# X's units with h's high and low parts side by side in 512 columns, the halves added on VectorE

### What does this kernel compute?

```python
h = rms_norm(x, mix_norm_g[layer])
proj = h @ w_in[layer]                      # 256 x 1024 by 1024 x 2560
xr, yg, q, k, v = jnp.split(proj, splits, axis=-1)
xr = causal_depthwise_conv(xr, lru_conv_w[layer], lru_conv_b[layer])   # 4 taps
y_lru = rg_lru(xr, w_a, b_a, w_i, b_i, lam) * jax.nn.gelu(yg)
...
mixed = jnp.concatenate([rms_norm(y_lru, g1), rms_norm(y_attn, g2)], axis=-1)
x = x + mixed @ w_out[layer]
```

### What does the change do?

The x units no longer use the three products of 256 columns per chunk of 128 rows. `x_unit` multiplies the weight's high part by h's high and low parts as 512 columns, which fill the whole bank, and the weight's low part by h's high part into the first half. The two halves have to be added: ScalarE copies the second half to `gate_i` (`x_out`), VectorE adds it to the first half into `gate_r` (`x_join`), and both steps of the convolution read `gate_r` in SBUF instead of the bank. The new steps are put into the queues of ScalarE and VectorE between the old ones, and `conv_first` stands later in ScalarE's queue.

```diff
@@ -416,10 +417,14 @@
                                scale=1.0 / HEAD_DIM).then_inc(qk_rms_done, 1)
 
 
+            def x_out(c):
+                act.wait_ge(unit_used, U_X + c + 1)
+                act.activation(gate_i[:, c, :], X_ACC[c][:, SEQ:2 * SEQ], ACT.Copy).then_inc(x_cross, 1)
+
             def conv_first(c):
-                act.wait_ge(unit_used, U_X + c + 1)
+                act.wait_ge(x_joined, c + 1)
                 w3 = CONV_W + (LRU_CONV - 1) * LC + c
-                act.activation(xc[:, c, :], X_ACC[c][:, 0:SEQ], ACT.Identity, bias=par[:, CONV_B + c:CONV_B + c + 1],
+                act.activation(xc[:, c, :], gate_r[:, c, :], ACT.Identity, bias=par[:, CONV_B + c:CONV_B + c + 1],
                                scale=par[:, w3:w3 + 1]).then_inc(conv_base, 1)
 
 
@@ -443,8 +448,8 @@
             squares(3, K_ACC[1], U_X - 1)
             roots(2)
             his(12, 13)
-            conv_first(0)
-            conv_first(1)
+            x_out(0)
+            x_out(1)
 
             act.wait_ge(q_scale_done, 1)
             for c in range(LC):
@@ -452,17 +457,21 @@
                 act.activation(q_T[:, c, :], QK_T[c][:, 0:SEQ], ACT.Copy, scale=q_scale[:, c:c + 1])
                 act.activation(k_T[:, c, :], QK_T[c][:, SEQ:2 * SEQ], ACT.Copy,
                                scale=par[:, K_G:K_G + 1]).then_inc(qkT_read, 1)
+                if c < 2:
+                    conv_first(c)
             his(14)
 
             act.activation(lam_z, par[:, LAMBDA:LAMBDA + LC], ACT.Abs).then_inc(lam_exp, 1)
-            conv_first(2)
+            x_out(2)
             act.wait_ge(lam_exp, 1)
             act.activation(lam_u, lam_z, ACT.Exp, scale=-1.0).then_inc(lam_exp, 1)
             exps(0)
+            conv_first(2)
             exps(1)
             his(15)
+            x_out(3)
+            exps(2)
             conv_first(3)
-            exps(2)
             exps(3)
             his(16)
 
@@ -724,11 +733,15 @@
                                       ALU.mult).then_inc(qk_norm, 1)
 
 
+            def x_join(c):
+                dve.wait_ge(x_cross, c + 1)
+                dve.tensor_tensor(gate_r[:, c, :], X_ACC[c][:, 0:SEQ], gate_i[:, c, :], ALU.add).then_inc(x_joined, 1)
+
             def conv_rest(c):
                 dve.wait_ge(conv_base, c + 1)
                 for back in range(1, LRU_CONV):
                     col = CONV_W + (LRU_CONV - 1 - back) * LC + c
-                    tap = dve.scalar_tensor_tensor(xc[:, c, back:SEQ], X_ACC[c][:, 0:SEQ - back],
+                    tap = dve.scalar_tensor_tensor(xc[:, c, back:SEQ], gate_r[:, c, 0:SEQ - back],
                                                    par[:, col:col + 1], xc[:, c, back:SEQ], ALU.mult, ALU.add)
                     if back < LRU_CONV - 1:
                         link(tap)
@@ -768,13 +781,17 @@
             head_sums(3)
             head_norms(2, K_ACC)
             los(12, 13)
+            x_join(0)
+            x_join(1)
             conv_rest(0)
             conv_rest(1)
             los(14)
             shift(0)
+            x_join(2)
             shift(1)
             conv_rest(2)
             los(15)
+            x_join(3)
             shift(2)
             shift(3)
             conv_rest(3)
@@ -1107,6 +1124,17 @@
                 pe.matmul(X_ACC[c][:, SEQ:2 * SEQ], w_gate[:, 1, c, :], xc[:, c, :], start=True,
                           stop=True).then_inc(gates_done, 1)
 
+            def x_unit(c):
+                u, acc = U_X + c, X_ACC[c]
+                whi, wlo = by_chunk(w_hi[u % RING]), by_chunk(w_lo[u % RING])
+                split(u)
+                for kc in range(KC):
+                    pe.matmul(acc[:, :], whi[:, kc, :], h_both[:, kc, :, :].rearrange("p b t -> p (b t)"),
+                              start=kc == 0, stop=False)
+                for kc in range(KC):
+                    ins = pe.matmul(acc[:, 0:SEQ], wlo[:, kc, :], h_hi[:, kc, :], start=False, stop=kc == KC - 1)
+                ins.then_inc(unit_used, 1)
+
             def y_unit(c):
                 cols_unit(U_Y + c, Y_ACC[c // 2][:, SEQ * (c % 2):SEQ * (c % 2 + 1)])
 
@@ -1114,14 +1142,14 @@
                 rows_unit(U_Q + j, U_Q, Q_ACC, hT_lo)
             for j in range(4):
                 rows_unit(U_K + j, U_K, K_ACC)
-            cols_unit(U_X, X_ACC[0][:, 0:SEQ])
-            cols_unit(U_X + 1, X_ACC[1][:, 0:SEQ])
+            x_unit(0)
+            x_unit(1)
             pe.wait_ge(qk_norm, 2 * TT)
             for c in range(LC):
                 transpose_qk(c)
-            cols_unit(U_X + 2, X_ACC[2][:, 0:SEQ])
+            x_unit(2)
             score_pair(0)
-            cols_unit(U_X + 3, X_ACC[3][:, 0:SEQ])
+            x_unit(3)
             score_pair(2)
             y_unit(0)
             pe.wait_ge(gates_landed, 16)
```

More of the change, by code:

```diff
@@ L190, in build_layer @@
         conv_base, conv_done = sem("conv_base"), sem("conv_done")
+        x_cross, x_joined = sem("x_cross"), sem("x_joined")
         gates_done, gates_read = sem("gates_done"), sem("gates_read")
```

### What does the profiler show before the change?

The page is one execution under the profiler, slowest core; times in us unless marked ns, Lnnn a source line. Parts: engine busy times, 40 slices in busy tenths (PEclk is TensorE's granted clock), DMA queues, the critical chain, the costliest instruction groups (busy, mean ns, idle before and its releaser), DMA issues.

```text
span 294.3 us, 4943 instructions
## 1 busy us (share of the span) xinstructions
PE 288.4 (98%) x1630; PEld 249.9 (85%) x1630; DVE 241.7 (82%) x438; ACT 201.4 (68%) x371; POOL 11.8 (4%) x29
## 2 busy tenths in 40 slices
PE   7999999999999999999999999999999999999995
PEld 7788999898788799888888888888888888888884
DVE  2998497898999677999978888888788888888864
ACT  5975498989694488888666666676666666776540
POOL 4000000900000000000000000000000000000000
PEclk9999999999999999999999999999999999999999
DMA  7999942132264702564747544453746544200004
GB/s 241 431 417 424 416 160 72 72 143 76 77 237 183 288 1 66 222 247 180 287 143 249 182 154 165 166 229 143 285 143 237 190 158 157 112 0 0 0 0 145
DMA packets 8127, 52.22 MB, mean 177 GB/s; under 512 B 912, under 2 KB 1168, under 8 KB 2224
## 3 DMA queue, kind: packets, MB, share of 16 engines
q1 hardware_dynamic: 7920, 51.38, 46.6%
q0 software_dynamic: 192, 0.64, 0.6%
HBM read 50.98 MB, written 1.05 MB: 177 GB/s over the span
## 4 chain that ended last, share of the span: by engine, by line
PE 94%; DMA 2%; DVE 1%; ACT 1%; issue 0%; SPq 0%; ACTq 0%; DVEq 0%
PE bank L1285 26%; PE bank L1001 16%; PE bank L1002 15%; PE bank L1005 15%; PE bank L1289 14%; DMA raw<-in_stream_dram 2%; PE bank L1257 1%; PE bank L1072 1%; PE bank L1188 1%; PE bank L1265 1%; PE bank L1099 1%; PE bank L1222 1%; PE bank L1066 1%; PE bank L1106 1%; PE bank L1107 1%; ACT p_T L540 0%
## 5 line engine op out<-in xcount | busy, mean ns | idle before, releaser
L656 DVE TENSOR_TENSOR w_lo<-raw,w_hi 128x1024 fp32r<-128x1024 f32 x93 | 111.0, 1221 | 8.0 <-ACT w_hi L355 7.3
L355 ACT ACTIVATE w_hi<-raw 128x1024 fp32r<-128x1024 f32 x87 | 89.0, 1056 | 5.5 <-PE bank L1005 4.5
L1285 PE MATMUL bank<-h_both,w_hi 128*128 128x512 f32 x336 | 83.6, 391 | 0.0
L1285 PEld LDWEIGHTS bank<-h_both,w_hi 128*128 128x128 f32 x336 | 61.6, 188 | 11.8
L1289 PEld LDWEIGHTS bank<-h_both,w_lo 128*128 128x128 f32 x336 | 45.8, 190 | 3.3
L1289 PE MATMUL bank<-h_both,w_lo 128*128 128x256 f32 x336 | 46.9, 282 | 0.0
L581 ACT ACTIVATE tanh_a<-bank 128x256 f32<-128x256 f32 x44 | 16.8, 382 | 40.8 <-PE bank L1289 40.1
L1002 PE MATMUL bank<-w_lo,act_hi 128*128 128x512 f32 (+1 forms) x90 | 34.8, 387 | 0.0
L1001 PE MATMUL bank<-w_hi,act_hi 128*128 128x512 f32 (+1 forms) x90 | 34.8, 387 | 0.0
L1005 PE MATMUL bank<-w_hi,act_lo 128*128 128x512 f32 (+1 forms) x90 | 34.6, 384 | 0.0
L589 ACT ACTIVATE xc<-ygate,par 128x256 f32<-128x256 f32 x44 | 26.2, 596 | 3.2 <-DVE ygate L929 3.1
(11 more groups left out here) (163 smaller groups left out, 390.2 us busy)
## 6 DMA issues: line engine op xcount, KB each, us to landing
raw<-in_stream_dram SPq DMA_DIRECT2D x46, 1024.0 KB, 4.8
x_tok<-in_x_dram SPq DMA_DIRECT2D x2, 512.0 KB, 3.8
raw<-in_stream_dram SPq DMA_DIRECT2D x2, 512.0 KB, 6.9
out_dram<-x_tok SPq DMA_DIRECT2D x3, 256.0 KB, 2.4
p_T<-in_gates_dram POOLq DMA_DIRECT2D x1, 512.0 KB, 9.0
out_dram<-x_tok SPq DMA_DIRECT2D x2, 128.0 KB, 2.3
par<-in_params_dram POOLq DMA_DIRECT2D x1, 117.0 KB, 4.9
```

The costliest lines, as they stand in the source:

```text
L355: act.activation(w_hi[u % RING][:, :], raw_unit(u), ACT.Copy).then_inc(hi_done, 1)
L656: dve.tensor_tensor(w_lo[u % RING][:, :], raw_unit(u), w_hi[u % RING][:, :].bitcast(F32), ALU.subtract).then_inc(lo_done, 1)
L1285: pe.matmul(acc[:, :], whi[:, kc, :], h_both[:, kc, :, :].rearrange("p b t -> p (b t)"), start=kc == 0, stop=False)
```

### How fast was the old version?

| what | value |
| --- | --- |
| time, median of 3 runs | 296.25 us (296.24 to 296.85) |
| the profiled execution: its own time, and its span | 296.02 us, 294.3 us |
| TensorE matmul busy | 288.4 us (98%) |
| TensorE weight load busy | 249.9 us (85%) |
| VectorE busy | 241.7 us (82%) |
| ScalarE busy | 201.4 us (68%) |
| GpSimd busy | 11.8 us (4%) |
| granted TensorE clock, all 40 slices of the span | 9 in tenths (90% or more) |
| 42.2 to 54.4 us: VectorE busy, ScalarE busy | 9.85 us, 10.69 us of 12.2 |
| 54.4 to 70.0 us: VectorE busy, ScalarE busy | 14.06 us, 14.62 us of 15.6 |
| ScalarE copies of 128 x 256 from PSUM (L452, L453) | 0.47 us each, starts at 38.22, 38.59, 38.95 |

### What was expected?

TensorE was taken to set the time, busy 288.4 of 294.3 us. VectorE 2.0 us late, less about 0.2 us slack, delays the output projection about 1.8 us: 296.25 + 1.8 gives 298.05; predicted 298.0 us, range 296.4 to 299.2.

### Did it help?

The edit cost 0.76% of the run time.

The changed kernel takes 298.6 us (median of 22 runs, 297.94 to 300.08) where the kernel before took 296.23 us beside it. The ratio is 1.0076, 95% interval 1.0063 to 1.0088: it is slower by about 2.3 us (2.37 us by the medians). The profiled execution took 298.18 us with a span of 296.5 us, 2.2 us longer than before.

What follows compares the result with a forecast made beforehand.

Steps and rivals of the forecast that it cites:

- The direction, and what decides it: Whole kernel: slower, chance 0.78, as a late VectorE makes TensorE's output projection start about 1.8 us late.
- TensorE's gain: Four units of X on TensorE, each 2.87 us against 2.79 us in the new form, give back about 0.3 us.
- The delay of VectorE at unit 16: On VectorE, the low part that started at 51.82 comes at about 53.8, 2.0 us later.
- the hand count: Queues of ScalarE and VectorE gone through instruction by instruction: last taps done at about 53.4, low part at about 53.8.
- The bare sums: Work added in X's stretch: 1.4 us of adds on VectorE and 1.5 us of copies on ScalarE, both nearly full.
- The opposite case of the prediction: Waits between ScalarE and VectorE absorb the added 1.4 us: 295.95 us, not slower; chances 0.09 faster, 0.13 the same.
- The last gate product: On TensorE, held up about 0.4 us by the last unit's base and taps, done at about 53.4 instead of 50.8.
- The slack at the output projection: Between VectorE's first low part of the mixed activations (80.12, lasting 0.4 us) and TensorE taking it (80.75): about 0.2 us.
- The second half of the attention product: Waits for a copy behind the square of y; late by about as much as the output projection, overlapping, not added.

### Why was the prediction right, and which of its terms were off?

The main cause of the loss is the place of the convolution. It now stands behind a copy on ScalarE and an add on VectorE, and its bases (`conv_first`, tap 3 and the bias) stand in ScalarE's queue between the copies of q and k and behind the exponentials, inside a chain in which ScalarE and VectorE wait for each other. With the same copies and adds in the queues but the convolution reading the bank as before, the stretch from the first matmul of x to the output projection grew by 0.69 us over the kernel before; with the convolution behind the sum it grew by 2.34 us. So 1.65 us of 2.34 are order and waits, and 0.69 us is added work. About 1.1 us of the 1.65 are lost early, where ScalarE waits for the first sum and where two bases stand between the copies of q and k; this part is read from the traces and was not tested by itself. About 0.5 us is the base of the last x unit, behind the exponentials of the third head: moved ahead of them, alone, it gave back 0.49 us.

**The direction, and what decides it: right.** The prediction said that ScalarE and VectorE would fall behind in x's stage and that TensorE, which sets the time before, would wait for them at the output projection. It forecast 298.0 us in 296.4 to 299.2; measured was 298.6 us. The low part of the weight unit 16, the first of v, came on VectorE at 54.25 us instead of 51.82, the first low part of the mixed activations at 82.55 instead of 80.12, the output projection at 83.18 instead of 80.75.

**TensorE's gain: right, and right that it does not count.** The prediction gave 0.3 us for four units. The first unit went from 2.87 to 2.76 us, the first two together gained 0.19 us and the fourth 0.07 us; from these four would give about 0.35 us, an estimate, as the third ends in a wait. With the new products alone 0.23 us arrived at the output projection. In the changed kernel with the products put back the stretch from the first matmul of x to the output projection was 51.39 us, with the new ones 51.32: 0.07 us arrive, since the rest only lengthens a wait. A matmul of 512 columns starts 0.23 us after the one before it and one of 256 columns 0.12 us, so merging two saves little. The Trainium skill, "TensorE: Matmul & The Clock Gate", section "Back-to-back issue gap", gives the isolated gap as the columns at 2.4 GHz and a fixed 2.5 ns, from which an estimate for eight merged pairs is 0.02 us a unit; the traces show 0.11 us, so here the fixed part is larger, but it is small in both. For a stream of weight loads and matmuls the same section gives about 131 ns a matmul at 512 columns; the traces show 227 ns (31.86 to 33.67 us for eight) at a granted clock of 1.0, so the measurement decides.

**The delay of VectorE at unit 16: right in kind, too small.** The prediction went through both queues and had 2.0 us; it was 2.43 us in the traces, 2.34 us counted from the first matmul of x. The prediction gives only the outcome of the hand count, not its steps, so how much of its nearness is reasoning and how much luck stays open; it named the waits of the two engines for each other, and order and waits together are most of the loss. The bare sums, 1.4 us for four adds and 1.5 us for four copies, are not what is paid: added to the kernel before, four adds alone cost 0.33 us, four copies alone 0.34 us. A copy was also priced too high: 0.4 us is nearer to how long it lasts (0.36 to 0.45 us), and from its start to the next start it takes 0.26 to 0.28 us. The opposite case of the prediction, that waits swallow the added work and leave 295.95 us, is tested by the kernel that has the copies and adds with a convolution that does not wait for them: the waits swallow most of the work (0.69 us of delay, 296.57 us), but not what stands in the chain.

**The last gate product: too small.** Forecast was a wait of about 0.4 us with the taps done at 53.4 us. The last taps began at 52.43 and took 1.52 us, to 53.95, and TensorE waited 0.87 us. This did not spoil the total: with the base of the last x unit moved ahead of the third head's exponentials the wait was gone and only 0.49 us were won, because TensorE meets VectorE again later.

**The slack at the output projection: the step that was mis-sized.** The prediction had the first low part of the mixed activations done 0.4 us after its start, took off 0.2 us of slack, and made 1.8 us of 2.0. There was none. From the start of that low part on VectorE to the start of the projection on TensorE it is 0.63 us in the changed kernel (82.55 to 83.18), where TensorE waits for it, and the same 0.63 us before (80.12 to 80.75). So before the change, too, TensorE began about as early as VectorE let it, and the delay of 2.43 us on VectorE came out as 2.43 us on TensorE. Counted from the first matmul of x, the delay was 2.34 us where 2.0 were forecast, and the slack 0 where 0.2 was: together 0.54 of the 0.57 us by which the forecast loss of 1.8 us lay under the measured 2.37.

**The second half of the attention product: not as told.** The prediction let it come out late by a wait of its own. TensorE came to the attention product at 80.00 us instead of 77.84 and ran it in the same 2.82 us, with no wait inside. Its 2.16 us of delay up to there came from three waits, for k's copies, for the taps, and for the copy of an earlier transpose, of which the prediction named only the second. Their idle time is 0.58, 0.87 and 0.43 us; counted from start to start the three cost 0.57, 1.14 and 0.62 us, the shorter units of x give back 0.26 us, and 0.09 us is the later start of x in this trace. The last wait, for the mixed activations, brought the delay to 2.43 us. That these are not added to VectorE's delay but contained in it was right.

The Trainium skill, "Perfetto Trace Analysis", section "Optimization Strategies", says that when TensorE idles for others, the engines that block the critical path are the ones to speed up. The traces agree: ScalarE and VectorE, which set the stretch here, are where the time was lost. Which of their instructions to move was not to be read from TensorE's longest new wait, though: with the 0.87 us at the last gate product gone the gain was 0.49 us.

### What carries over to other kernels?

When TensorE is at 98% and the two engines beside it are nearly full, saving a few tenths on TensorE by giving them a step each is a poor trade, and the price is not the sum of the steps: find the chain in which the two wait for each other, count what lands inside it (here the last add, 0.34 us, and the last base, 0.49 us, each paid in full), what lands in its gaps (three adds and most of the copies, nearly free), and where an engine now waits for a sum that it did not need before (here, with two bases that moved, 1.1 us of the 2.34). Here a step put between a product and its consumer cost most by where the consumer then stood in its queue and by the wait for the step, 1.65 us against 0.69 us for the work itself. Check the point where TensorE meets the delayed engine again; here there was no slack, and the whole delay arrived.

### What did the runs show that was not expected?

- The start of the x units scatters from 31.77 to 32.62 us between traces of kernels whose work up to there is the same; TensorE's wait for the low part of h (L1001, L1008, L1017 or L1018, by h_both) goes from 0.5 to 1.7 us with it. Where this scatter comes from was not looked into. It is larger than most effects here. Distances inside a trace agree far better: the common part behind the output projection, 210 us long, differs by 0.03 us at most over the eight traces, and the cost of the adds and of the copies, 0.67 us as a sum, was 0.69 us with both.
- The base of the convolution is not cheaper from SBUF: L427 took 0.58 to 0.60 us from `gate_r` where L422 of the kernel before took 0.55 to 0.57 us from the bank; a plain copy of the same size from the bank took 0.36 to 0.41 us.
